# A sample chunk's state updates with the row group innermost, and a projection block moved ahead of them

## What was changed

In `updates` the loop over the four row groups becomes the inner one, so the four completion signals of a round come at its end, each on the last product of its group. The first projection block moves from behind the prompt-state products to right behind the new values, into bank 6 in place of bank 4 (the third block goes to bank 4 in place of 6), and ScalarE reads it out before it copies the spread rows. The output products, which write bank 6, wait for that read. The second update round follows the prompt-state products directly. The wait for the second half's row copy moves to the third round, and one wait for the output copy falls away.

```diff
+    QB_BANK = (6, 5, 4, 7)
...
+                def next_part(b):
+
+                    act.wait_ge(unit_done, blocks_before + b + 1)
+                    nc.scalar.activation(QK[:, b, :], psum[QB_BANK[b]][:, 0:NT], ACT.Copy, scale=128 ** -0.5).then_inc(s["qk_ready"], 1)
...
+                next_part(0)
                 for hh in range(2):
                     act.wait_ge(s["row0_done"], hh + 1)
                     nc.scalar.activation(VR[hh][0], bank4(4 * hh + 3), ACT.Copy).then_inc(s["row0_ready"], 1)
...
-                for b in range(4):
-                    act.wait_ge(unit_done, blocks_before + b + 1)
-                    nc.scalar.activation(QK[:, b, :], psum[4 + b][:, 0:NT], ACT.Copy, scale=128 ** -0.5).then_inc(s["qk_ready"], 1)
+                for b in range(1, 4):
+                    next_part(b)
...
-                    for g in range(4):
-                        if r:
-                            pe.wait_ge(s["su_ready"], 4 * (r - 1) + g + 1)
-                        for n in range(4):
-                            h, x = 2 * (r % 2) + n // 2, n % 2
+                    for n in range(4):
+                        h, x = 2 * (r % 2) + n // 2, n % 2
+                        for g in range(4):
+                            if r and n == 0:
+                                pe.wait_ge(s["su_ready"], 4 * (r - 1) + g + 1)
                             ins = mm(bank4(g)[:, n, :], KR[hh][x][32 * g:32 * g + TS, h, :], VR[hh][x][32 * g:32 * g + TS, h, :], start=True, stop=True)
-                        ins.then_inc(s["su_done"], 1)
+                            if n == 3:
+                                ins.then_inc(s["su_done"], 1)
...
-                    core.block_of_slot(pe, N_QB + b // 2, b % 2, 4 + b, [core.HQ[b // 2]] * 3)
+                    core.block_of_slot(pe, N_QB + b // 2, b % 2, QB_BANK[b], [core.HQ[b // 2]] * 3)
...
                 values(0)
                 values(1)
+                next_block(0)
                 rows(0)
                 rows(1)
...
                 updates(0)
                 pe.wait_ge(s["at_ready"], 6)
+                pe.wait_ge(s["qk_ready"], 1)
...
-                pe.wait_ge(s["row1_ready"], 2)
-                next_block(0)
                 updates(1)
                 pe.wait_ge(s["s_ready"], 5)
                 next_block(1)
                 pe.wait_ge(s["kr1_in"], 16 * 8)
+                pe.wait_ge(s["row1_ready"], 2)
                 updates(2)
-                pe.wait_ge(s["oT_ready"], 5)
                 next_block(2)
```

## What the kernel has to compute

```python
v_new = value - jnp.einsum('bhld,bhdv->bhlv', kcd, S)
o = jnp.einsum('bhld,bhdv->bhlv', q * jnp.exp(G)[..., None], S) + jnp.einsum('bhtj,bhjv->bhtv', qk, v_new)
S_new = S * jnp.exp(GL)[..., None] + jnp.einsum('bhjd,bhjv->bhdv', k * jnp.exp(GL - G)[..., None], v_new)
# the projection that the next mixer (GLA) starts from, with h the normed input:
q_b, k_b = h @ w_in[:, C_QB:C_QB + 512], h @ w_in[:, C_KB:C_KB + 512]
```

## The kernel as it stood

| | |
|---|---|
| time, median of 3 runs | 918.2 us (916.18 to 928.0) |
| span of the profiled execution (its page gives no other time for it) | 920.2 us |
| TensorE matmul busy | 859.5 us, 93% |
| TensorE weight load busy | 715.1 us, 78% |
| VectorE busy | 407.1 us, 44% |
| ScalarE busy | 303.4 us, 33% |
| mean granted TensorE clock | 0.941 of full |

### Profiler output for the unedited kernel

The page is one execution under the profiler, slowest core; times in us unless marked ns, Lnnn a source line. Parts: engine busy times, 40 slices in busy tenths (PEclk is TensorE's granted clock), DMA queues, the critical chain, the costliest instruction groups (busy, mean ns, idle before and its releaser), DMA issues. The chain is left out here.

```text
span 920.2 us, 16205 instructions
## 1 busy us (share of the span) xinstructions
PE 859.5 (93%) x6828; PEld 715.1 (78%) x6828; DVE 407.1 (44%) x690; ACT 303.4 (33%) x604; POOL 211.0 (23%) x242
## 2 busy tenths in 40 slices
PE   8999988989799989999899999997999999999984
PEld 6988877979786979865699999997996566666451
DVE  4688874444423533154485422672341232232223
ACT  6585555323134137333264444233101001010003
POOL 8611316656120101101242007755000000000000
PEclk7999999999966889999799999999989999999997
DMA  8934106100001369601494545440579999999991
GB/s 225 308 97 136 47 1 169 30 1 2 1 7 47 92 208 306 197 10 47 165 307 143 180 140 181 138 143 41 184 315 368 421 420 420 422 420 421 420 397 56
DMA packets 98021, 175.51 MB, mean 191 GB/s; under 512 B 9076, under 2 KB 84436, under 8 KB 85605
## 3 DMA queue, kind: packets, MB, share of 16 engines
q1 hardware_dynamic: 97944, 174.42, 53.0%
HBM read 163.13 MB, written 10.95 MB: 189 GB/s over the span
## 5 line engine op out<-in xcount | busy, mean ns | idle before, releaser
L277 PE MATMUL ps<-rounded,rounded 128*128 128x304 f32 x632 | 198.0, 313 | 4.1 <-PEq L1320 1.6
L279 PE MATMUL ps<-rounded,rounded 128*128 128x304 f32 x632 | 193.4, 306 | 0.0
L278 PE MATMUL ps<-hL,rounded 128*128 128x304 f32 x504 | 154.8, 307 | 0.0
L277 PEld LDWEIGHTS ps<-rounded,rounded 128*128 128x128 f32 x632 | 121.6, 192 | 17.2 <-issue 13.1
L279 PEld LDWEIGHTS ps<-rounded,rounded 128*128 128x128 f32 x632 | 121.8, 193 | 0.0
L265 POOL TENSOR_TENSOR rounded<-ring,rounded 128x2048 fp32r<-128x2048 f32 x16 | 73.4, 4586 | 198.7 <-ACT rounded L259 143.6
L265 DVE TENSOR_TENSOR rounded<-ring,rounded 128x2048 fp32r<-128x2048 f32 x32 | 74.7, 2333 | 59.6 <-ACT rounded L259 59.3
L278 PEld LDWEIGHTS ps<-hL,rounded 128*128 128x128 f32 x504 | 97.8, 194 | 0.1
L259 ACT ACTIVATE rounded<-ring 128x2048 fp32r<-128x2048 f32 x48 | 91.4, 1909 | 18.4 <-PE ps L279 16.2
L1131 PE MATMUL ps<-arena 128*128 128x128 f32 (+1 forms) x576 | 64.7, 277 | 1.5 <-DVE arena L1036 1.1
L1131 PEld LDWEIGHTS ps<-arena 128*128 128x128 f32 (+1 forms) x576 | 62.2, 192 | 3.1 <-DVE arena L1036 1.8
(11 more groups left out here) (404 smaller groups left out, 1546.5 us busy)
## 6 DMA issues: line engine op xcount, KB each, us to landing
ring<-in_w_in SPq DMA_DIRECT2D x36, 1024.0 KB, 8.2
ring<-in_expert_w_gate SPq DMA_DIRECT2D x16, 1024.0 KB, 20.9
ring<-in_expert_w_up SPq DMA_DIRECT2D x16, 1024.0 KB, 15.9
ring<-in_expert_w_down SPq DMA_DIRECT2D x16, 1024.0 KB, 23.9
arena<-in_expert_w_down SPq DMA_DIRECT2D x12, 1024.0 KB, 21.2
arena<-in_expert_w_gate SPq DMA_DIRECT2D x12, 1024.0 KB, 21.4
arena<-in_expert_w_up SPq DMA_DIRECT2D x12, 1024.0 KB, 24.3
ring<-in_w_proj_a SPq DMA_DIRECT2D x4, 1024.0 KB, 5.1
```

The source lines that it names most:

```text
L277: self.nc.tensor.matmul(self.psum[b][:, 0:NT], h[:, j, c], xh(j), start=(j == 0), stop=False)
L278: self.nc.tensor.matmul(self.psum[b][:, 0:NT], h[:, j, c], xl(j), start=False, stop=False)
L279: ins = self.nc.tensor.matmul(self.psum[b][:, 0:NT], lo[:, j, c], xh(j), start=False, stop=(j == KB - 1))
```

## Measured

The kernel now needs 1.1% less time.

| | before | with the change |
|---|---|---|
| time, median of 4 runs | 919.62 us (916.18 to 928.0) | 911.03 us (908.23 to 911.77) |
| ratio, 95% interval | | 0.9885 (0.9838 to 0.9932) |
| span of the profiled execution | 920.2 us | 908.8 us |
| TensorE matmul busy | 859.5 us | 846.4 us |
| mean granted TensorE clock | 0.941 | 0.948 |

The kernel became 1.2% faster. To see where, three points are compared in the two traces: the start of the second half's new-value products (280.59 us before, 279.10 after), the first projection matmul of the third stage (327.02 and 317.37 us), and the end (920.2 and 908.8 us). The stretch between the first two points, in which all that is changed lies, went from 46.43 to 38.27 us: 8.2 of the 11.4 us. Ahead of it, 1.5 us differ, and behind it 1.8 us.

A forecast was written before the change was run, and what follows sets the result against it. TensorE was taken as the limit where the change acts, with a barrier at the stage's end waiting for TensorE and SyncE. The terms 3 + 2.5 + 3.2 - 2.6 gave 6 us off: 912 us, range 905 to 918.

The forecast's parts named there:

- A round at 1.8 us at full clock, about 5.5 us off the four rounds: Update rounds, row group innermost: neighbouring groups overlap; 3 us off rounds two to four, about 2.5 us off the first.
- The 2.5 us for the first round: First update round: about 2.5 us saved by overlapping row groups, beside 3 us for rounds two to four.
- The moved dense block keeps the clock up and gives 3.2 us more: Row, output and prompt-state products behind the moved projection block: about half the full-clock gain, 3.2 us.
- About 2.6 us given back at the end, by a waiting fourth round and later stores: Stage's end: signals come at a round's end, so the fourth round waits about 1 us, last stores come about 1.6 us later.
- the forecast 1.6 us: Stage's end: the last stores come about 1.6 us later after the last update round.
- The strongest way to the other side: small products, bunched, hold the clock at half: Small products until the second block, and the first block, at half clock, stores later: about 920 us; no separate chance given.
- The sum, 6 us off: Whole kernel: 3 + 2.5 + 3.2 - 2.6 = 6 us off, passing through to the end.

## Looking back

### Why the prediction was right, and which of its terms were not

The main cause of the gain is the order of the update products. With the row group innermost, neighbouring products lie in different groups of TensorE's rows and overlap: a round of 32 instructions took 1.17 us instead of 2.82 at full clock, 37 ns an instruction against 88. With this order alone in the old kernel the time was 0.9882 of before (0.9814 to 0.9950), much as with the whole change (0.9885, 0.9838 to 0.9932). With the old order put back and all else of the change kept it was 0.9993 (0.9956 to 1.0030). When all products read one row group, with banks, signals and places as in the change, a round at full clock took 3.83 us. So the row group has to change; changing the bank at each product is not enough. Whether the row groups need a bank each was not tried.

The Trainium skill, in "TensorEngine Tiling (Array Packing)", section "Tiling Modes", says that different tiles can load weights and multiply in parallel, and its overview gives up to 4 times for a contraction of at most 32. The traces agree on the overlap; the factor here, for 4 rows and 128 columns in float32, is 2.82 / 1.17 = 2.4.

Below, "the stretch" runs from the start of the second half's new-value products to the first matmul of the third stage: 46.43 us before, 38.27 us with the change, each from one profiled execution. The changed kernel and the one with the old order put back are the cleanest pair: their traces reach the start of the stretch together (279.10 and 279.12 us), and the stretch is 38.27 against 49.13 us, where the medians of all runs differ by 10.8 us.

Step by step:

- *A round at 1.8 us at full clock, about 5.5 us off the four rounds.* Right in kind, sized too small. The price, 56 ns an instruction, leaned on the third stage's updates, 72 ns at 256 columns; at 128 columns it was 37 ns. The 2.5 us for the first round had no working: at half clock 1.8 us would be about 3.3, an estimate from 5.13 / 2.82, and so 1.9 us off. It came to 3.6 us (5.06 to 1.51 us), with the clock still full for a part of it. The four rounds together went from 13.49 to 6.78 us.
- *The moved dense block keeps the clock up and gives 3.2 us more.* This is the term that failed: no run shows it as a gain of the change. The row products did go to full clock, 6.24 to 3.63 us, in the runs with the move. But the clock was back at 0.50 for the output and prompt-state products (6.73 us against 7.29), for the second round (about 2.3 us, against 1.11 with the order alone) and for most of the second block, which took 5.24 us instead of 3.54. With the old order and the moves, the first two rounds took 4.60 and 4.90 us and the second and third blocks 5.50 and 6.24 us, at or near the 1.2 GHz level; the median, 921.79 us, was that of before (921.85). Beside the new order the moves shortened the stretch from 40.03 to 38.27 us, but the medians are 911.42 and 911.03 us, and no difference in time can be told from the scatter. The lower level had moved; it had not gone. The interval of the run with the old order would still allow some 4 us, so a smaller gain is not excluded.
- *About 2.6 us given back at the end, by a waiting fourth round and later stores.* Right in kind. The fourth round waited 0.33 us, not 1. The last stores' issue ended 6.6 us after the fourth round instead of 4.9, which is the forecast 1.6 us, because VectorE's last additions (4.22 us) begin at the end of the round and SyncE's last stores wait for them. TensorE's gap to the next stage grew from 1.6 to 4.2 us, and about 1.35 us of that growth is no loss: the last block ended earlier, since it took 3.60 us instead of 4.95. Leaving out the two stores that wait made the gap 1.7 us. The price that the prediction did not have comes behind it: the clock falls in the longer gap (0.75 in it, against 1.00 in the shorter one), and the next stage's first block takes 5.61 us, mostly at half clock, where it took 3.51 without those stores. Against the kernel before this costs about 1 us: there the block took 3.6 us, but TensorE then waited 1.06 us for a load.
- *The strongest way to the other side: small products, bunched, hold the clock at half.* This happened, from about 288.8 to 301.4 us. It did not decide, because the overlapped rounds are short at either level, 2.0 us where one ran wholly at half clock. In the kernel with the old order and the moves, where a round took over 4 us in such a stretch, no gain was left.

The same page of the Trainium skill, in "Performance Considerations", says that tiling speeds up TensorE but not the emptying of PSUM. The trace agrees: VectorE's additions for the third and the fourth round still took 4.22 us each beside products of 1.17 us, and the fourth round's, with the stores behind them, now set the stage's end.

The sum, 6 us off, came out near the measured 8.6 us between the medians. That is in part luck: the rounds gave more than was put down for them, and the moves none that shows in the time, so that two errors of opposite sign met.

What stays open: in the two profiled executions, 1.5 us ahead of the stretch and 1.8 us behind it, and 4.4 us ahead of it with the order alone, lie in unchanged code. The traces show a different granted clock there: from 20 to 30 us it was 0.67 before, 0.75 with the change and 0.81 with the order alone, and from 265 to 270 us 0.50, 0.50 and 0.88. No run was made to explain why.

### What to carry to other kernels

When small products lie in different row groups of TensorE, issue them so that neighbouring instructions change the row group, each group with a bank of its own: the work is the same, and a round here went from 2.82 to 1.17 us. Then look at what waits for the last signal of the round, since signals that used to come one by one now come together: here leaving out the two stores that wait for it made the gap between the stages 2.5 us shorter, and the clock did not fall in it. A dense block that was moved to keep the clock up in one place lost it in another here; add up the parts on both sides before counting a gain.

### What the runs showed of the hardware that was not expected

With all products in one row group but the bank changing at each, a round took 3.83 us at full clock, 120 ns an instruction, where the old order, eight instructions to a row group and bank before both changed, took 2.82 us, 88 ns. So changing the bank without changing the row group did not help and seems to cost. The two runs differ in one thing more: the former stays in the same 4 partitions for the whole round and reads the same rows for four products in turn. These were not tried apart.
